# Half of a turn's expert routes moved into the turn that gathers them, in a four-layer decoder trunk

## The diff under test

- Each turn's routes of pairs 2 and 3 (heads 4 to 7) are made in the turn itself, at its beats 34, 40, 46 and 52, 58, 64, from scores held in a new buffer `later`. In turn 0, pair 1 too is made inside the turn, at beats 2, 6, 10.
- The foreground of turn T + 1 makes only pairs 0 and 1 (turn 0: only pair 0), 18 beats apart with 6 beats between parts.
- Exponent and gate normalisation are done per pair, not once for all four. For pairs made inside the turn they stand 4 and 8 beats behind the middle part.
- The query stage starts at 160 instead of 156 (mixer 0) and 163 instead of 162 (mixer 2), before scaling by 1.15.
- The first copy of activations to PSUM (`hidden(0)`) is issued behind the second norm's features, not behind the whole foreground.

```diff
+LATE = (2, 3)
+LATE_AT = ((34, 40, 46), (52, 58, 64))
+FIRST_AT = (2, 6, 10)
+def late_routes(turn):
+    out = {(LATE_AT[j][part]): (LATE[j], part) for j in range(2) for part in range(3)}
+    if turn == 0:
+        out |= {FIRST_AT[part]: (1, part) for part in range(3)}
+    return out
+def late_beats(turn, part, more):
+    return {beat + more: pair for beat, (pair, p) in late_routes(turn).items() if p == part}
...
-        q, step, scale = 156, 8, 1.15
+        q, step, scale = 160, 8, 1.15
...
-        q, step, scale = 162, 8, 1.15
+        q, step, scale = 163, 8, 1.15
...
-        b |= {("route", j, part): at + 8 + 2 * part for part in range(3)}
-    b |= {"gate": q + step * 3 + 15, "gates": q + step * 3 + 17}
-    return {name: round(at * scale) for name, at in b.items()}
+    b = {name: round(at * scale) for name, at in b.items()}
+    for j in range(2):
+        first = b["score_take", 0] + 1 + 18 * j
+        b |= {("route", j, part): first + 6 * part for part in range(3)}
+        b |= {("gate", j): first + 14, ("gates", j): first + 17}
+    return b
...
-        SC = cut(6144, 2048).rearrange("p (c n) -> p c n", c=16)
+        SC = cut(6144, 1024).rearrange("p (c n) -> p c n", c=8)
+        SC2 = later[:, :].rearrange("p (c n) -> p c n", c=8)
... ScalarE
+                pair = late_beats(turn, 1, 4).get(beat)
+                if pair is not None:
+                    exponents(turn, pair)
...
+            def exponents(turn, j):
+                mine_ = slice(PAIR * j, PAIR * (j + 1))
+                act.wait_ge(shift_ready, turn * PAIRS + j + 1)
+                act.activation(gate[:, turn % TILES, mine_], gate[:, turn % TILES, mine_], ACT.Exp).then_inc(gate_exp, 1)
...
                 norm_features(T, "ffn", B)
+                if T == 0:
+                    hidden(0)
...
-                    to_features((T, "score_q", j), SC[:, quads, :])
-                at(B["gate"])
-                act.wait_ge(shift_ready, due(shift_ready, PAIRS))
-                act.activation(gate[:, T % TILES, :], gate[:, T % TILES, :], ACT.Exp).then_inc(gate_exp, 1)
+                    if j == LATE[0] and T:
+                        act.wait_ge(idx_ready, T * PAIRS)
+                    to_features((T, "score_q", j), scored(j))
+                for j in range(2 if T else 1):
+                    at(B["gate", j])
+                    exponents(T, j)
...
             foreground(0)
-            hidden(0)
... VectorE
+                late = late_routes(turn).get(beat)
+                if late is not None:
+                    (route_keys, route_pairs, route_rows)[late[1]](turn, late[0])
+                late = late_beats(turn, 1, 8).get(beat)
+                if late is not None:
+                    gates(turn, late)
...
-                for j in range(PAIRS):
+                for j in range(2 if T else 1):
                     at(B["route", j, 0])
                     route_keys(T, j)
                     at(B["route", j, 1])
                     route_pairs(T, j)
                     at(B["route", j, 2])
                     route_rows(T, j)
-                at(B["gates"])
-                dve.wait_ge(gate_exp, due(gate_exp))
-                ...
+                    at(B["gates", j])
+                    gates(T, j)
+            def gates(turn, j):
+                dve.wait_ge(gate_exp, turn * PAIRS + j + 1)
+                g3 = gate[:, turn % TILES, PAIR * j:PAIR * (j + 1)].rearrange("p (h k) -> p h k", h=2)
+                do(dve.tensor_reduce(stat[:, 3, 0:2], g3, AX.X, ALU.add))
+                do(dve.reciprocal(stat[:, 3, 8:10], stat[:, 3, 0:2]))
+                do(dve.tensor_tensor(g3, g3, stat[:, 3, 8:10].unsqueeze(2).to_broadcast([P, 2, TOPK]), ALU.mult))
```

More of the change, by code:

```diff
@@ L299, in trunk @@
         acc = sb("acc", [P, D])
+        later = sb("later", [P, D])
         diag = sb("diag", [P, DIAGS, P])
@@ L430, in trunk, with scored @@
         KEYST = cut(4096, 2048).rearrange("p (c n) -> p c n", c=16)
-        SC = cut(6144, 2048).rearrange("p (c n) -> p c n", c=16)
+        SC = cut(6144, 1024).rearrange("p (c n) -> p c n", c=8)
+        SC2 = later[:, :].rearrange("p (c n) -> p c n", c=8)
+        def scored(j):
+            return (SC, SC2)[j // 2][:, 4 * (j % 2):4 * (j % 2) + 4, :]
         E = [cut(2048 * i, 2048) for i in range(3)]
@@ L1373, in route_keys @@
                 dve.wait_ge(tp_free[slot], use + 1)
-                top16(SC[:, 4 * j:4 * j + 4, :], 4, val, nidx)
+                top16(scored(j), 4, val, nidx)
             def route_pairs(T, j):
```

## The program it belongs to

```python
def _peer_ffn(h, w_q, sub_keys, u, v):          # 8 heads, 2 x 128 keys, top 16
    qh = (ht @ w_q).reshape(T, PK_HEADS, 2, PK_DQ // 2)
    s = jnp.einsum('thcd,hcnd->thcn', qh, sub_keys)
    s_a, i_a = lax.top_k(s[:, :, 0], PK_TOPK)
    s_b, i_b = lax.top_k(s[:, :, 1], PK_TOPK)
    cand_s = (s_a[..., :, None] + s_b[..., None, :]).reshape(T, PK_HEADS, PK_TOPK * PK_TOPK)
    cand_i = (i_a[..., :, None] * PK_NKEYS + i_b[..., None, :]).reshape(...)
    top_s, sel = lax.top_k(cand_s, PK_TOPK)
    idx = jnp.take_along_axis(cand_i, sel, axis=-1)
    gate = jax.nn.softmax(top_s, axis=-1)
    # per token and head, 16 rows of u and of v (each 1024 wide) are gathered by idx
    act = jax.nn.gelu(jnp.einsum('td,thkd->thk', hb, u[ib]), approximate=False)
    return jnp.einsum('thk,thkd->td', gb * act, v[ib])
```

## Baseline

| what | value |
|---|---|
| time, median of 3 | 3589.77 us |
| the profiled execution | 3597.2 us |
| its span | 3595.4 us |
| TensorE busy | 2705.6 us (75%) |
| VectorE busy | 2404.4 us (67%) |
| GpSimd busy | 2042.5 us (57%) |
| ScalarE busy | 670.4 us (19%) |
| bytes moved by DMA | 1353.23 MB, mean 376 GB/s |
| gathers of u and v, share of 16 DMA engines' span | 76.5% |

### Its profile

One profiled execution on the slowest core, in us unless ns is written; L12 is line 12 of the kernel. 1 busy time (PEld: TensorE's weight loads), 2 busy tenths in 40 slices (PEclk: granted clock), 3 DMA queues, 4 the chain that ended last, 5 costly groups with the idle time before them and its releaser, 6 DMA issues.

```text
span 3595.4 us, 29301 instructions
## 1 busy us (share of the span) xinstructions
PE 2705.6 (75%) x9449; PEld 1468.2 (41%) x9449; DVE 2404.4 (67%) x4981; ACT 670.4 (19%) x1386; POOL 2042.5 (57%) x2062
## 2 busy tenths in 40 slices
PE   7647787777786787678787787877778687874578
PEld 5544444333442355253353533535335343441123
DVE  3495859756678576763568545686778758696664
ACT  2112311112112131111111111112221222120111
POOL 0044764757546574564645646455674647647776
PEclk9778999899998999899898899998988899997988
DMA  7279999999989999899999999999999999989999
GB/s 267 82 275 383 408 402 361 388 403 408 400 329 404 404 409 398 327 401 402 407 397 370 402 402 406 398 370 402 405 403 401 344 401 408 401 303 398 409 410 370
DMA packets 431095, 1353.23 MB, mean 376 GB/s; under 512 B 35376, under 2 KB 35616, under 8 KB 430944
## 3 DMA queue, kind: packets, MB, share of 16 engines
q0 software_dynamic: 295280, 1074.26, 76.5%
q1 hardware_dynamic: 129712, 262.22, 19.4%
q10 hardware_dynamic: 5952, 14.88, 1.2%
HBM read 1350.17 MB, written 1.05 MB: 376 GB/s over the span
## 4 chain that ended last, share of the span: by engine, by line
DMA 34%; DVE 23%; PE 21%; POOL 15%; issue 7%; ACT 0%; DVEq 0%; SPq 0%; PEldq 0%; POOLq 0%; ACTq 0%
DMA ring<-in_pk_v,idx 15%; POOL ring L517 15%; DMA ring<-in_pk_u,idx 10%; PE VA L538 7%; DMA wring<-in_hg_w_in 6%; DVE ring L1092 6%; PE PP L599 5%; PE PP L605 4%; DVE nidx L1363 2%; DVE small L1363 2%; DMA wring<-in_rt_w_in 2%; DVE val L1360 2%; DVE small L1360 1%; DVE acc L1098 1%; DVE one L1409 1%
## 5 line engine op out<-in xcount | busy, mean ns | idle before, releaser
L538 PE MATMUL VA<-ring,diag 128*128 128x512 f32 x3072 | 1556.4, 646 | 536.3 <-DMA ring<-in_pk_v,idx 524.9
L1092 DVE CUSTOM_DVE_ANT_0 ring<-ring,HP 128x1024 f32<-128x1024 f32 x1024 | 1232.5, 1219 | 736.2 <-DMA ring<-in_pk_u,idx 723.5
L517 POOL DMA_INDIRECT ring<-in_pk_v,idx x1024 | 1029.6, 1006 | 895.1 <-PE VA L538 457.1
L517 POOL DMA_INDIRECT ring<-in_pk_u,idx x1024 | 1006.9, 983 | 640.7 <-issue 266.0
L538 PEld LDWEIGHTS VA<-ring,diag 128*128 128x128 f32 x3072 | 583.4, 203 | 1365.5 <-DMA ring<-in_pk_v,idx 731.1
L599 PE MATMUL PP<-hT,wring 128*128 128x128 f32 x3584 | 451.4, 290 | 106.2 <-DMA wring<-in_hg_w_in 61.7
L599 PEld LDWEIGHTS PP<-hT,wring 128*128 128x128 f32 x3584 | 447.5, 207 | 139.8 <-DMA wring<-in_hg_w_in 55.7
L849 ACT ACTIVATE diag<-ident,act_v 128x128 f32<-128x128 f32 x768 | 279.9, 395 | 968.3 <-PE VA L538 790.0
L1098 DVE SCALAR_TENSOR_TENSOR acc<-ring,act_v,acc 128x1024 f32<-128x1024 f32 x256 | 328.8, 1284 | 192.9 <-DMA ring<-in_pk_v,idx 184.5
L605 PE MATMUL PP<-wring,hT 128*128 128x512 f32 x800 | 367.8, 615 | 45.4 <-DMA wring<-in_hg_w_in 24.1
L605 PEld LDWEIGHTS PP<-wring,hT 128*128 128x128 f32 x800 | 156.5, 198 | 251.9 <-issue 190.9
(11 more groups left out here) (200 smaller groups left out, 1533.2 us busy)
## 6 DMA issues: line engine op xcount, KB each, us to landing
wring<-in_hg_w_in SPq DMA_DIRECT2D x32, 2048.0 KB, 19.7
wring<-in_pk_w_q SPq DMA_DIRECT2D x32, 2048.0 KB, 21.2
wring<-in_rt_w_in SPq DMA_DIRECT2D x24, 2048.0 KB, 20.3
wring<-in_at_w_in SPq DMA_DIRECT2D x18, 2048.0 KB, 20.4
wring<-in_hg_w_out SPq DMA_DIRECT2D x8, 2048.0 KB, 21.2
ring<-in_pk_u,idx POOLq DMA_INDIRECT x1024, 13.7
ring<-in_pk_v,idx POOLq DMA_INDIRECT x1024, 14.1
wring<-in_rt_w_out SPq DMA_DIRECT2D x8, 2048.0 KB, 21.8
```

The source lines that it names most:

```text
L517: pool.indirect_dma_start(ring[:, r, :], None, src, bass.IndirectOffsetOnAxis(ap=idx[:, turn % TILES, n:n + 1], axis=0), element_offset=tu ...
L538: last = pe.matmul(VA[:, c * PANEL:(c + 1) * PANEL], diag[:, (done - 1) % DIAGS, :], ring[:, beat % RING, c * PANEL:(c + 1) * PANEL], star ...
L1092: dve.tensor_tensor_reduce(ring[:, r, :], ring[:, r, :], HP[:, :], 1.0, 0.0, ALU.mult, ALU.add, act_v[:, t, n:n + 1]).then_inc(u_used, 1)
```

## Timing with the edit

Faster: a run takes 1.7% less time than it did.

The kernel with the change takes 3534.61 us (median of 4 runs, 3529.78 to 3539.3), against 3591.33 us of the kernel before in the same comparison. The ratio is 0.9832, 95% interval 0.9819 to 0.9845. By the medians that is 57 us faster (by the interval, 56 to 65), where 88 were forecast.

A forecast was written before the change was run, and what follows sets the result against it. The prediction took expert-row transfers to bound the kernel where the change acts, and VectorE at seven places. It summed 3590 - 78 (dips) - 20 (start) + 10 (moved work) = 3502 us, range 3462 to 3545.

The forecast's parts named there:

- The sum: Forecast time of the whole kernel: 3590 - 78 - 20 + 10 = 3502 us.
- the dips: Slices holding the routes: transfers fall from about 404 GB/s to between 303 and 388, about 98 us lost.
- Four fifths of 98 us back from the dips: Routing stages: moving two of each turn's four routes and spacing the rest regains 78 us of lost transfer.
- 10 for the moved work: Three turns running the layer-0 or layer-3 mixer ahead: moved routes cause VectorE backlogs of some 3 us each, costing 10 us.
- The slower case: Early-beat gates wait for ScalarE, it for TensorE's panels; about 220 us exposed against 98 regained, about 3690 us; slower 0.04.
- A start worth 20 us: First turn: early activations copy lets dot products begin after the first pair, regaining 20 of about 21 us.

## Review

### Why the prediction held in direction and overstated the gain

The measured 3534.61 us lies in the forecast range of 3462 to 3545 us and on the forecast side, but 33 us above the 3502 forecast. The sum missed one term, a wait worth 39 us, and the near agreement of the other terms is in part luck.

1. **What bounds the kernel: right.** The prediction said that the transfers of expert rows bound the kernel, except in seven routing stages, where four routes in a row on VectorE starve them. Outside the dips and the two ends, nearly all of the 40 slices of the span stand at 397 to 410 GB/s before and after. The Trainium skill, "Perfetto Trace Analysis", "Roofline", puts the ceiling of a single active core's 16 DMA engines at about 435 GB/s; the 410 seen here lies under it.

2. **Four fifths of 98 us back from the dips, 78 us, less 10 for the moved work: the mechanism was right, but the wait on the new gates was left out.** With turn 0 alone treated as in the change the kernel took 3566.86 us; moving the routes of the other turns too gave only 3566.86 - 3534.61 = 32 us more. **The main cause of the shortfall is that VectorE waits for ScalarE at pair 0's gates.** The change normalises pair 0's gates before pair 1's route, but ScalarE's program has the copies for all four query panels ahead of pair 0's exponent. VectorE stood still there for 15.5 to 22.2 us in each of seven turns, 128.7 us together, and freed no ring row. With nothing changed but the place of these gates, behind pair 1's route, the waits were gone and the kernel took 3495.66 us, 39 us less. The moving of the routes is then worth 3566.86 - 3495.66 = 71 us, where the sum had 78 - 10 = 68 (the 71 also hold the query stage's later start, which no run separates). So the step that failed is that the forecast took the gates of the routes that stay to be free. No row stood behind the four fifths, and that 71 came so near 68 is in part luck. In the kernel with the waits gone, the eight slices (of 40) in which the forecast had counted 98 us of lost transfer lack about 3 against 404 GB/s, so nearly all of it came back, while the other slices between the ends lack 33 us instead of 16.

3. **The slower case named the right pair of engines in the wrong place.** It had VectorE waiting for ScalarE, and ScalarE for TensorE's panels, at the gates in the early beats of a turn. At those gates the trace shows almost nothing; all eight long waits, 144.3 us together, are at pair 0's gates behind the query stage, seven late in a turn and one ahead of turn 0. It also priced exposed time one for one. In fact 128.7 us of waiting cost 39 us: in each of the seven waits GpSimd could still issue 2 to 6 gathers into free rows of the ring, and the rows already under way kept landing. Its 3690 us comes out only with the 20 us of the start taken off as well, which it does not say: 3590 + 220 - 98 - 20 = 3692.

4. **A start worth 20 us: right in size, it measured 24 (17 to 36 by its interval).** That is the kernel with only turn 0 changed, 3566.86 against 3591.0 us. The reason given for it was wrong in one part: that the early copy of activations to PSUM let the dot products begin. With the copy put back behind ScalarE's whole foreground the kernel took 3533.54 us, the same as with the change, since VectorE waited 15.6 us for pair 0's exponent there anyway and the copy followed 0.4 us behind. The gain is that three of the first turn's routes now run under the gathers.

5. **10 us for the moved routes on top of the next mixer's own work: no such loss shows in the kernel with the change; with the waits gone it is about 6 us.** The term was meant for the turns that run the layer-0 or layer-3 mixer ahead, turns 0, 5 and 6, some 3 us each. In the kernel with the change, stretches with late routes in turns 5 and 6 show no loss (the third busy time of a row is VectorE's, the last number GB/s):

```profile
2440.00:2460.00 20.00, 15.10 (x28) 6.37 (x29) 19.39 (x63) 1.40 (x3) 9.50 (x10) 0.84 1.03 401
2460.00:2480.00 20.00, 19.21 (x45) 8.32 (x44) 19.43 (x43) 6.26 (x9) 8.67 (x8) 0.99 1.03 401
...
2870.00:2890.00 20.00, 15.21 (x36) 6.31 (x35) 19.62 (x67) 6.31 (x10) 9.10 (x10) 1.00 1.03 400
```

   VectorE is 97 to 98% busy there, as the forecast expected, and the rate stays at 400 to 401 GB/s. In the kernel with pair 0's gates behind pair 1's route, the late routes of turns 5, 6 and 7 do cost transfers:

```profile
2413.00:2480.00 67.00, 56.62 (x151) 26.05 (x149) 64.57 (x160) 19.42 (x30) 35.02 (x35) 0.97 1.01 389
2825.00:2893.00 68.00, 60.70 (x157) 27.69 (x155) 65.61 (x161) 19.85 (x31) 35.68 (x35) 0.95 1.00 385
3198.00:3265.00 67.00, 47.58 (x82) 18.00 (x80) 65.48 (x183) 10.07 (x25) 46.44 (x46) 0.83 0.99 379
```

   Against 404 GB/s that is 2.5 and 3.2 us in turns 5 and 6, the size that the forecast gave, and 0.6 us in turn 0 (401 GB/s from 263 to 343 us). Turn 7, which has no mixer ahead, loses 4.1 us, so the mixer's work is not needed for such a loss. Why these stretches lose only in the faster kernel is not shown.

### What to carry to other kernels

When a step is split so that a part of it runs earlier, follow each part's producer on the other engines through their own program order: here the consumer moved up and the producer stayed behind four query panels, which took 39 of a possible 3591.0 - 3495.66 = 95 us. A full engine is not yet a loss, and neither is an idle one; the loss begins when the ring's rows run out and the engine that issues the gathers has none left to fill. So read the transfer rate in windows of 20 us beside the engine's busy time, and look for the gaps between issues. Putting a consumer behind other useful work of its own engine can remove a wait; moving the producer up instead was tried only at turn 0.

### What the runs showed that was not expected

- The same kind of wait had very different prices. Taking the 15.6 us wait of turn 0 away changed nothing (3534.67 against 3534.61 us); taking seven waits of 15.5 to 22.2 us away gave 39 us, 5.6 us each. At turn 0 the gathers had only just begun to fill the ring, and GpSimd issued 13 of them during the wait. In the seven others it issued 2 to 6 and then stood still until VectorE freed a row.
- The turns differ, for two reasons. The waits are much alike, but GpSimd's pause between two gathers is not: it was 10.7 us in turns 1 and 2 and 20.3 to 21.4 us in turns 0, 3, 4, 5 and 6. In turn 2 GpSimd issued its last gather 7.9 us into the wait, and after the wait one dot product comes ahead of pair 1's route and frees a row at once. In turn 6 it stopped 4.1 us into the wait, and afterwards the route comes first (MAX8 at 3129.66 us) and the next dot product starts at 3135.01 us. Over 70 us from just before the wait, turns 1 and 2 lose about 2.4 and 2.9 us of transfer against 404 GB/s, turns 0, 3, 4 and 5 about 7 to 10. Turn 6 loses 19. Its pause is as long as that of turn 5, but no weight loads are left to fill it: the last of the kernel is issued at 3087.5 us, while in turn 5 one of 2 MB is issued in the middle of the pause. The kernel with the change, VectorE, GpSimd and SyncE, then both pauses by windows:

```profile
1395.25 0.19 DVE L1478 TENSOR_REDUCE stat<-gate 128x2 f32<-128x32 f32 x1 [16.43 <-ACT gate L888]
...
1395.89 1.22 DVE L1137 CUSTOM_DVE_ANT_0 ring<-ring,HP 128x1024 f32<-128x1024 f32 x1
...
1397.39 0.94 POOL L544 DMA_INDIRECT ring<-in_pk_v,idx  x1 [9.77 <-DVE act_v L1137]
...
2707.48 0.37 SPq L498 DMA_DIRECT2D wring<-in_hg_w_in  x1
...
3136.51 0.94 POOL L544 DMA_INDIRECT ring<-in_pk_v,idx  x1 [20.41 <-DVE act_v L1137]
2695.00:2725.00 30.00, 21.86 (x108) 14.29 (x108) 12.49 (x49) 5.24 (x11) 6.68 (x7) 0.90 1.01 388
3111.00:3141.00 30.00, 24.39 (x118) 15.79 (x116) 11.78 (x48) 5.24 (x11) 6.66 (x8) 0.96 0.64 242
```

  No run changed the pause or the weight loads alone.
